# First norm's factor applied where the projection's products leave PSUM, in a fused encoder step

## The chip, the cores and the metric

One Trainium2 chip, all 8 cores, one launch. The metric is the device time of one execution in microseconds (us), taken on the slowest core; lower is better. Engines by the names of the trace: PE is TensorE (PEld its weight loads), DVE is VectorE, ACT is ScalarE, POOL is GpSimd, SP is SyncE, which here only issues DMAs.

## The reference, cut to what matters

```python
def _rmsnorm(x, g):
    y = xf * lax.rsqrt(jnp.mean(jnp.square(xf), axis=-1, keepdims=True) + EPS)
    return (y * g.astype(jnp.float32)).astype(x.dtype)
...
h = _rmsnorm(y_p, norm1_g[layer])          # (1, 2048, 1024); sample group: (1, 32, 1024)
z = h @ w_in                               # 512+512+512+8+256+256+512+16+512 columns
fq, fk, fv, fl, gq, gk, gv, gg, gr = jnp.split(z, SPLIT_IDX, axis=-1)
```

Everything is float32. Behind it come forgetting attention, gated linear attention (GLA), output projection and SwiGLU; the change touches none of these.

## The kernel before

The program has three stages with a barrier of all engines between them: `project`, `attend`, `merge_and_ffn`. The change is in `project` alone. Each core computes the keys, values and gates of all 2048 prompt tokens and the 32 new ones (this part is repeated on every core), then the queries of its own 260 tokens.

**Tiling.** Tokens stand in blocks: block 0 is the 32 new tokens, blocks 1 to 4 are 512 prompt tokens each, block 5 the core's own 260. A block of 512 comes in two halves of 256 tokens; `XS` numbers the ten pieces, i = 0 for block 0, 1 and 2 for block 1, up to 7 and 8 for block 4, and 9 for block 5. x lies turned: 128 features on the partitions, 8 groups `k` of them one behind the other along the free axis.

**A unit** is one output tile: 24 matmuls, 8 groups by 3 passes, since every float32 factor is split into a high and a low part (high·high, high·low, low·high) and multiplied as fp32r. Kinds k, f, gk, q, gq and gr come out turned (features on partitions, tokens on columns), v and gv in rows (128 tokens on partitions, 512 columns). `UNITS` lists all 79 in PE's order; a block of 512 has 15: k0 to k3, f, gk0, gk1, four v, four gv. A unit takes one of 6 PSUM banks in turn, so unit u waits until unit u-6 has been taken out.

**A piece's way in block 0 to 4 (before).** ACT loads x (`load_x`), squares it (`square`, L414); DVE sums over the groups (`sum_squares`, L541, into `ssum`); PE sums over the partitions with a matrix of ones (`total`, L653); ACT takes the root (`root`, L421), DVE the reciprocal and then x·g·inv in place, 8 instructions (`scale`, L548 and L552); ACT copies that to the high part (`high_h`, L425) and POOL subtracts for the low part (`low_h`, L385). PE waits for `h_lo` ahead of a block's first unit. The weights' high part is ACT's (`high_w`, L429), their low part a subtraction that POOL and DVE do in turn (`subtract_w`, L293).

**Out of PSUM (`out`).** Turned units by ACT (L449), rows by DVE (L561), into one of 4 stage buffers, from which SP stores them. A key unit also gives a high part (ACT, L448) and a low part (DVE, L566) in `k_parts`, two buffers deep, stored by two DMAs (L325).

**What sets the order.** No scheduler: each engine's function runs through u = 0 to 78 and, at each u, does what tables name for it (`LOAD_X_AT`, `SQUARE_AT`, `ROOT_AT`, `HIGH_AT`, `F_AT`, `GATE_AT`, `W_AT`). For blocks 3, 4 and 5 x is loaded at the first unit of the block before. Every engine works its own list in order and waits on semaphores; PE issues `total(i)` between two units, so that a late sum stops the units behind it. With F as the number of a block's first unit, `total` of the next block's first piece stands behind unit F+2.

Of the kernel before, what the change touches and what calls it, by code (L numbers as in the profile page):

```python
# [16 lines left out]
F32 = mybir.dt.float32  # L17
# [7 lines left out]
P = 128  # L25
# [87 lines left out]
def turned_units(b):  # L113
    return [("k", j, b) for j in range(4)] + [("f", 0, b)] + [("gk", j, b) for j in range(2)]
# [6 lines left out]
UNITS = (turned_units(0) + turned_units(1) + rows_units(0) + rows_units(1)  # L121
# [9 lines left out]
NSTAGE = 4  # L131
# [14 lines left out]
def norm_at(i):  # L146

    b, h, n = XS[i]
    return load_at(b) + 2 + 3 * h if b >= 2 else -1
# [5 lines left out]
HIGH_AT = {norm_at(i) + 2: i for i in range(3, NXS)}  # L155
# [3 lines left out]
W_AT = {i: 7 + i for i in range(NW1 - 7)}  # L159
# [19 lines left out]
def project(nc, d):  # L179
    with ExitStack() as ctx:  # L180
# [9 lines left out]
        with nc.sbuf_tensor("x_square", [P, 2, KD * BLK], F32) as x_square:  # L190
            pass
# [5 lines left out]
        k_parts = sb("k_parts", [P, 2, 2, BLK], F32R)  # L197
        ones = sb("ones", [P, P])
        ssum = sb("ssum", [P, 2, OWN])
        rms = sb("rms", [P, 2, OWN])  # L200
        inv = sb("inv", [P, OWN])
# [15 lines left out]
        filled, c_in = sem("filled"), sem("c_in")  # L217
# [3 lines left out]
        scaled, h_hi, h_lo = sem("scaled"), sem("h_hi"), sem("h_lo")  # L221
        w_hi, w_lo = sem("w_hi"), [sem("w_lo_pool"), sem("w_lo_dve")]
        unit_done, t_out, r_out = sem("unit_done"), sem("t_out"), sem("r_out")
        key_hi, key_lo, parts_stored = sem("key_hi"), sem("key_lo"), [sem("parts_stored0"), sem("parts_stored1")]
# [46 lines left out]

        def xs_view(i, ring):
# [18 lines left out]
        def subtract_w(e, s):  # L291
            e.wait_ge(w_hi, s + 1)
            e.tensor_tensor(w_part(s, LO), raw_w(s), w_part(s, HI).bitcast(F32), ALU.subtract).then_inc(w_lo[s % 2], 1)  # L293

        @block.sync
        def _(sp):
# [21 lines left out]
            def store_parts(u):  # L318
# [5 lines left out]
                for part, name in ((HI, "k_hi"), (LO, "k_lo")):  # L324
                    sp.dma_start(d[name][j * P:(j + 1) * P, token(b):token(b) + BLK], k_parts[:, i % 2, part].bitcast(F32))\  # L325
                        .then_inc(parts_stored[i % 2], 16)
# [20 lines left out]
            load_w(0)  # L347
            sp.dma_start(g1[:], d["norm1_g"]).then_inc(c_in, 16)
# [3 lines left out]
            for s in range(1, NW1):  # L352
                load_w(s)
# [17 lines left out]
            for i in range(2):  # L371
                sp.wait_ge(parts_stored[i], 32 * (len(KEYS) // 2))
# [6 lines left out]
        def _(pool):  # L379
# [3 lines left out]
            def low_h(i):  # L383
                pool.wait_ge(h_hi, i + 1)
                pool.tensor_tensor(xs_view(i, h_ring[LO]), xs_view(i, x_raw), xs_view(i, h_high).bitcast(F32), ALU.subtract).then_inc(h_lo, 1)  # L385

            subtract_w(pool, 0)
            low_h(0)
            subtract_w(pool, 2)
# [3 lines left out]
            low_h(1)  # L393
            subtract_w(pool, 4)
            low_h(2)
            subtract_w(pool, 6)
            for u in range(NU):
                if u in W_AT and W_AT[u] % 2 == 0:
                    subtract_w(pool, W_AT[u])
                if u in HIGH_AT:  # L400
                    low_h(HIGH_AT[u])

        @block.scalar
        def _(act):
# [7 lines left out]
            def square(i):  # L412
                act.wait_ge(x_in[i], 16)
                act.activation(xs_view(i, x_square), xs_view(i, x_raw), ACT.Square).then_inc(squared, 1)  # L414

            def root(i):
                n = XS[i][2]
                act.wait_ge(totaled, i + 1)
                if i >= 2:
                    act.wait_ge(inverted, i - 1)  # L420
                act.activation(rms[:, i % 2, 0:n], ps[:, B_NORM, 0:n], ACT.Sqrt, scale=1.0 / D, bias=eps[:]).then_inc(rooted, 1)  # L421

            def high_h(i):
                act.wait_ge(scaled, i + 1)
                act.activation(xs_view(i, h_high), xs_view(i, x_raw), ACT.Copy).then_inc(h_hi, 1)  # L425
# [5 lines left out]
            def out(u):  # L431
                kind, j, b = UNITS[u]
                if kind in ROWS_KINDS:
                    return
                act.wait_ge(unit_done, u + 1)
                if kind == "f":
                    if b:
                        act.wait_ge(logf_stored, 16 * b)
                        act.wait_ge(gate_done, 2 * b)
                    dst = zf[0:FW, 0:block_width(b)]  # L440
                else:
                    wait_stage(act, u)
                    dst = stage_of(u)
                if UNITS[u] in KEYS:
                    i = KEYS.index(UNITS[u])
                    if i >= 2:
                        act.wait_ge(parts_stored[i % 2], 32 * (i // 2))
                    act.activation(k_parts[:, i % 2, HI], bank(u), ACT.Copy).then_inc(key_hi, 1)  # L448
                act.activation(dst, bank(u), ACT.Copy, scale=SCALE if kind == "q" else 1.0).then_inc(t_out, 1)  # L449
# [40 lines left out]
            act.wait_ge(c_in, 64)  # L490
            square(0)
            high_w(0)
            root(0)
            high_w(1)
            high_h(0)
            square(1)
            high_w(2)
            root(1)
            square(2)
            high_w(3)  # L500
            high_h(1)
            root(2)
            high_w(4)
# [1498 lines left out]
```

## Time and profile before

| what | us |
|---|---|
| three runs, median | 1120.71 (1120.42 to 1177.14) |
| profiled execution, its own time | 1125.54 |
| span of its slowest core (7); fastest core (6) | 1124.0; 1106.4 |
| PE busy on core 7 | 936.1 (83% of the span) |
| DVE, ACT, POOL busy | 498.2, 355.0, 244.0 |
| mean granted TensorE clock, core 7 | 0.870 |

The page's chain of work that ended last gives no help for this stage: it is traced only near the end. The stretch to read is that up to the first barrier, about 470 us, where PE's list of 79 units sets the end; the first unit begins at 38.46 us. Idle time of another engine there costs nothing by itself; idle time of PE does.

### The profile page before, as it was taken

How to read it: one execution, taken by the hardware profiler on the slowest of the kernel's cores; microseconds unless marked ns; L12 is line 12 of the kernel's file. 1: busy time of each engine (PE TensorE's matmuls, PEld its weight loads, DVE VectorE, ACT ScalarE, POOL GpSimd, SP SyncE). 2: the span in 40 equal slices, each digit the busy share in tenths (PEclk: the TensorE clock that was granted, in tenths of full speed). 3: DMA queues.
4: the chain of work that ended last, by engine and by line, in shares of the span. 5: the costliest groups of instructions: out<-in, count | busy, mean ns of one | idle time of the engine just before them, and what ended most of it. 6: DMA issues, size and time to landing. Idle time of an engine off the chain costs nothing. (4 is left out here: it accounts for less than half of the span.)

```text
span 1124.0 us, 16095 instructions; the slowest of 8 cores (1106.4 to 1124.0 us)
## 1 busy us (share of the span) xinstructions
PE 936.1 (83%) x5528; PEld 774.4 (69%) x5528; DVE 498.2 (44%) x798; ACT 355.0 (32%) x580; POOL 244.0 (22%) x117
## 2 busy tenths in 40 slices
PE   0699998999999999704589788988893879999995
PEld 0697686677678678701257576766673869999995
DVE  2831563542640371025665435344412457777422
ACT  2522221401421431120333434233311544444431
POOL 2440021200110120133222122222000414444440
PEclk9999999999999999955686689676665889999998
DMA  9113314213213524198963545620004626556611
GB/s 291 59 31 95 118 58 150 66 68 140 85 68 104 178 76 142 46 224 194 254 176 111 122 102 143 215 48 20 20 1 133 252 83 195 174 183 225 210 54 39
DMA packets 60975, 139.18 MB, mean 124 GB/s; under 512 B 10304, under 2 KB 29520, under 8 KB 55984
## 3 DMA queue, kind: packets, MB, share of 16 engines
q1 hardware_dynamic: 58432, 127.48, 38.0%
q10 hardware_dynamic: 2464, 10.66, 3.0%
q8 instruction: 47, 0.77, 0.3%
q14 instruction: 32, 0.26, 0.1%
HBM read 108.77 MB, written 29.35 MB: 123 GB/s over the span
## 5 line engine op out<-in xcount | busy, mean ns | idle before, releaser
L1860 PE MATMUL ps_ffn<-h,wsp_n 128*128 128x260 f32 x1056 | 130.3, 286 | 4.7 <-DVE h L1807 4.6
L1860 PEld LDWEIGHTS ps_ffn<-h,wsp_n 128*128 128x128 f32 x1056 | 129.6, 190 | 5.9 <-issue 5.8
L697 PE MATMUL ps_project<-h_high,w_high 128*128 128x512 f32 (+2 forms) x320 | 118.7, 371 | 2.0 <-POOL h_low L385 2.0
L1686 POOL TENSOR_TENSOR wsp_n<-wraw_n,wsp_n 128x1024 fp32r<-128x1024 f32 (+1 forms) x34 | 88.0, 2587 | 144.2 <-ACT wsp_n L1728 144.2
L697 PE MATMUL ps_project<-h_high,w_low 128*128 128x512 f32 (+2 forms) x320 | 117.2, 366 | 0.0
L697 PE MATMUL ps_project<-h_low,w_high 128*128 128x512 f32 (+2 forms) x320 | 116.8, 365 | 0.0
L1035 POOL TENSOR_TENSOR kx<-kx,kr 128x1024 f32<-128x1024 f32 (+1 forms) x27 | 61.5, 2283 | 223.9 <-ACT kx L1088 223.9
L697 PE MATMUL ps_project<-w_high,h_high 128*128 128x512 f32 (+1 forms) x272 | 107.1, 394 | 0.0
L385 POOL TENSOR_TENSOR h_low<-x_raw,h_high 128x2048 fp32r<-128x2048 f32 (+2 forms) x10 | 42.5, 4249 | 295.6 <-ACT h_high L425 295.6
L697 PE MATMUL ps_project<-w_low,h_high 128*128 128x512 f32 (+1 forms) x272 | 106.0, 390 | 0.0
L697 PE MATMUL ps_project<-w_high,h_low 128*128 128x512 f32 (+1 forms) x272 | 106.0, 390 | 0.0
L1728 ACT ACTIVATE wsp_n<-wraw_n 128x1024 fp32r<-128x1024 f32 (+1 forms) x68 | 76.9, 1133 | 52.5 <-PE ps_ffn L1860 52.3
L1435 PE MATMUL ps_attend<-ka,qa 128*128 128x512 f32 x48 | 29.7, 619 | 56.9 <-DVE qb L1170 34.3
L697 PEld LDWEIGHTS ps_project<-h_high,w_high 128*128 128x128 f32 x320 | 68.2, 213 | 10.9 <-issue 2.5
L697 PEld LDWEIGHTS ps_project<-h_low,w_high 128*128 128x128 f32 x320 | 68.4, 214 | 8.0
L697 PEld LDWEIGHTS ps_project<-h_high,w_low 128*128 128x128 f32 x320 | 68.0, 213 | 8.1
L1686 DVE TENSOR_TENSOR wsp_n<-wraw_n,wsp_n 128x1024 fp32r<-128x1024 f32 (+1 forms) x34 | 45.6, 1345 | 53.3 <-ACT wsp_n L1728 53.3
L1467 PE MATMUL ps_attend<-pt,va 128*64 128x256 f32 (+15 forms) x256 | 55.7, 362 | 15.9 <-DVE ot L1196 15.9
L1860 PE MATMUL ps_ffn<-a,wsp_n 128*128 128x260 f32 x528 | 65.7, 285 | 0.0
L1860 PEld LDWEIGHTS ps_ffn<-a,wsp_n 128*128 128x128 f32 x528 | 64.3, 188 | 0.4
L697 PEld LDWEIGHTS ps_project<-w_high,h_high 128*128 128x128 f32 (+1 forms) x272 | 49.8, 183 | 17.7 <-issue 6.1
L1789 DVE TENSOR_TENSOR a<-act_in,a 128x260 fp32r<-128x260 f32 x22 | 52.8, 2398 | 18.0 <-ACT a L1762 17.1
(196 smaller groups left out, 1537.7 us busy)
## 6 DMA issues: line engine op xcount, KB each, us to landing
w_raw<-in_w_in SPq DMA_DIRECT2D x24, 512.0 KB, 12.5
wraw_n<-in_w_gate SPq DMA_DIRECT2D x22, 512.0 KB, 3.5
wraw_n<-in_w_up SPq DMA_DIRECT2D x22, 512.0 KB, 5.0
wraw_n<-in_w_down SPq DMA_DIRECT2D x16, 704.0 KB, 4.7
x_raw<-in_x_all ACTq DMA_DIRECT2D x8, 1024.0 KB, 8.9
cache<-in_cache_k SPq DMA_DIRECT2D x8, 1024.0 KB, 13.5
cache<-in_cache_v SPq DMA_DIRECT2D x8, 1024.0 KB, 6.9
out_new_kT<-stage SPq DMA_DIRECT2D x16, 256.0 KB, 3.3
```

Source lines behind the costliest of these rows:

```text
L385: pool.tensor_tensor(xs_view(i, h_ring[LO]), xs_view(i, x_raw), xs_view(i, h_high).bitcast(F32), ALU.subtract).then_inc(h_lo, 1)
L697: last = pe.matmul(out, lhs, rhs, start=k == 0 and m == 0, stop=k == KD - 1 and m == 2)
L1035: pool.tensor_tensor(x, x, kr[:, b:b + 1, :, 0:n].to_broadcast([P, 2, 2, n]), ALU.mult).then_inc(kx_step, 1)
L1435: pe.matmul(out, qa[:, b, rows], ka[:, b, cols], start=True, stop=False)
L1467: last = pe.matmul(ps[0:HD, B_FO, first:OP], va[:, (h // 2) % 2, key, (h % 2) * HD:(h % 2 + 1) * HD], pt[:, m % 2, base + first:base + OP] ...
L1686: return e.tensor_tensor(wsp[:, t % SPLIT, LO, 0:k], wraw[:, t % RAW, 0:k], wsp[:, t % SPLIT, HI, 0:k].bitcast(F32), ALU.subtract)
L1728: act.activation(wsp[:, t % SPLIT, HI, 0:k], wraw[:, t % RAW, 0:k], ACT.Copy).then_inc(w_hi, 1)
L1789: dve.tensor_tensor(a2[:, LO, n], act_in[:, n % 2], a2[:, HI, n].bitcast(F32), ALU.subtract).then_inc(a_lo, 1)
L1860: last = pe.matmul(bank(t), wsp[:, t % SPLIT, w, k], rhs, start=i == 0 and k == 0 and m == 0, stop=(kind != "down" or i == 1) and k == dep ...
```

## The change

x is no longer scaled by inv ahead of the products. The high part is x·g on ACT, 8 instructions each with a per-partition factor read from `g1`, and the low part is one combined instruction per group on DVE (8). The factor 1/rms is multiplied in when a unit leaves PSUM: turned units are now taken out by DVE, with `inv_row` as second input; rows units by ACT with a per-partition factor from `inv_col`. `total` issues, beside the product with ones, one narrow product (128x1) for each 128 tokens, to get the sum with the tokens on the partitions. The keys' high part now reads the stage buffer, and its low part is issued behind the next unit's `out`; `k_parts` has one buffer instead of two, the stage 3 instead of 4. All weight subtractions are POOL's. `g1` is the first load, its semaphore its own; the first units stand in a new order; squares, `total`, `W_AT` move.

```diff
-UNITS = (turned_units(0) + turned_units(1) + rows_units(0) + rows_units(1)
+UNITS = (turned_units(0)[0:2] + turned_units(1, "k") + turned_units(0)[2:5] + turned_units(1, "gk") + turned_units(0, "gk")
+         + rows_units(0) + turned_units(1, "f") + rows_units(1)
-NSTAGE = 4
+NSTAGE = 3
-    return load_at(b) + 2 + 3 * h if b >= 2 else -1
+    return load_at(b) + 4 + 3 * h if b >= 2 else -1
-HIGH_AT = {norm_at(i) + 2: i for i in range(3, NXS)}
+INVERT_AT = {norm_at(i) + 2: i for i in range(3, NXS)}
-        k_parts = sb("k_parts", [P, 2, 2, BLK], F32R)
+        k_parts = sb("k_parts", [P, 2, BLK], F32R)
...  gpsimd
+            for s in range(4):
+                subtract_w(pool, s)
...  scalar
             def square(i):
                 act.wait_ge(x_in[i], 16)
+                if i:
+                    act.wait_ge(summed, i)
+            def high_h(i):
+                slot_free(act, XS[i][0])
+                for k in range(KD):
+                    last = act.activation(hi[:, k], x[:, k], ACT.Copy, scale=g1[:, k:k + 1])
+                last.then_inc(h_hi, 1)
             def out(u):
                 if kind in ROWS_KINDS:
+                    act.wait_ge(inverted, last_xs(b) + 1)
+                    act.activation(stage_of(u), bank(u), ACT.Copy, scale=inv_col[0:rows, b % 2, j:j + 1]).then_inc(r_out, 1)
+                elif UNITS[u] in KEYS:
+                    wait_out(act, u)
+                    if i:
+                        act.wait_ge(parts_stored, 32 * i)
+                    act.activation(k_parts[:, HI], stage_of(u), ACT.Copy).then_inc(key_hi, 1)
...  vector
+            def low_h(i):
+                dve.wait_ge(h_hi, i + 1)
+                for k in range(KD):
+                    last = dve.scalar_tensor_tensor(out=lo[:, k], in0=x[:, k], scalar=g1[:, k:k + 1], in1=hi[:, k],
+                                                    op0=ALU.mult, op1=ALU.subtract)
+                last.then_inc(h_lo, 1)
             for u in range(NU):
                 if u:
                     out(u - 1)
+                if u >= 2:
+                    low_keys(u - 2)
+                if u in SQUARE_AT:
+                    low_h(SQUARE_AT[u])
+                    sum_squares(SQUARE_AT[u])
+                if u in INVERT_AT:
+                    invert(INVERT_AT[u])
...  tensor
+                last = pe.matmul(ps[:, B_NORM, 0:n], ones[:], ssum[:, 0:n], start=True, stop=True)
+                for t, rows in tiles:
+                    last = pe.matmul(ps[0:rows, B_NORM, OWN + t:OWN + t + 1], ssum[:, P * t:P * t + rows], ones[:, 0:1], start=True, stop=True)
-            for i in range(3):
-                total(i)
             for u in range(NU):
                 unit(u)
-                if u in SQUARE_AT:
-                    total(SQUARE_AT[u])
+                if u in (0, 3, 4):
+                    total({0: 0, 3: 1, 4: 2}[u])
+                if u - 1 in SQUARE_AT:
+                    total(SQUARE_AT[u - 1])
```

What this moves, on the engines that wait or are waited for. ACT in block 2, before, from the load of x for block 3 to the high part of its first piece (`k_parts` and `stage` are the taking out of keys k0 to k3, `x_square` and `h_high` those of piece 5):

```order
L410 DMA x_raw<-in_x_all 128x2048 [waits unit_done]
L410 DMA x_raw<-in_x_all 128x2048
L448 ACTIVATE k_parts<-ps_project 128x512 [waits unit_done,projected2_stored,parts_stored0]
L449 ACTIVATE stage<-ps_project 128x512
L448 ACTIVATE k_parts<-ps_project 128x512 [waits unit_done,projected3_stored,parts_stored1]
L449 ACTIVATE stage<-ps_project 128x512
L414 ACTIVATE x_square<-x_raw 128x2048 [waits x_in5]
L448 ACTIVATE k_parts<-ps_project 128x512 [waits unit_done,projected0_stored,parts_stored0]
L449 ACTIVATE stage<-ps_project 128x512
L421 ACTIVATE rms<-ps_project,eps 128x256 [waits totaled,inverted]
```

The same place on ACT after the change:

```order
L408 DMA x_raw<-in_x_all 128x2048 [waits unit_done]
L408 DMA x_raw<-in_x_all 128x2048
L446 ACTIVATE stage<-ps_project,inv_col 128x512 [waits unit_done,inverted,projected0_stored]
L452 ACTIVATE k_parts<-stage 128x512 [waits t_out,parts_stored] x4
L414 ACTIVATE x_square<-x_raw 128x2048 [waits x_in5,summed]
L420 ACTIVATE h_high<-x_raw,g 128x256 [waits unit_done]
L420 ACTIVATE h_high<-x_raw,g 128x256 x7
L428 ACTIVATE rms<-ps_project,eps 128x256 [waits totaled,inverted]
```

The square stood behind two of the block's key units; it now stands behind all four, each of whose copies waits for the parts of the key before it, and the eight `h_high` have moved from behind the root to the square.

DVE in block 2 after the change, from the taking out of k0 to that of f (`k_parts` rows are `low_keys`, `h_low` and `ssum` those of piece 5):

```order
L581 SCALAR_TENSOR_TENSOR stage<-ps_project,inv_row 128x512 [waits unit_done,inverted,projected1_stored]
L581 SCALAR_TENSOR_TENSOR stage<-ps_project,inv_row 128x512 [waits unit_done,inverted,projected2_stored]
L589 TENSOR_TENSOR k_parts<-stage,k_parts 128x512 [waits key_hi,t_out]
L581 SCALAR_TENSOR_TENSOR stage<-ps_project,inv_row 128x512 [waits unit_done,inverted,projected0_stored]
L589 TENSOR_TENSOR k_parts<-stage,k_parts 128x512 [waits key_hi,t_out]
L581 SCALAR_TENSOR_TENSOR stage<-ps_project,inv_row 128x512 [waits unit_done,inverted,projected1_stored,key_lo]
L589 TENSOR_TENSOR k_parts<-stage,k_parts 128x512 [waits key_hi,t_out]
L543 SCALAR_TENSOR_TENSOR h_low<-x_raw,g,h_high 128x256 [waits h_hi]
L543 SCALAR_TENSOR_TENSOR h_low<-x_raw,g,h_high 128x256 x7
L552 TENSOR_REDUCE ssum<-x_square 128x256 [waits squared,totaled]
L581 SCALAR_TENSOR_TENSOR zf<-ps_project,inv_row 40x512 [waits unit_done,inverted,logf_stored,gate_done]
```

A key's low part is issued behind the next unit's `out`, and `ssum` now stands behind the eight `h_low`, where before it stood alone and POOL made the low part later.

PE around the same piece after the change, from the end of the unit gk0 to the start of gk1:

```order
L720 MATMUL ps_project<-h_low,w_high 128x512
L720 MATMUL ps_project<-h_high,w_low 128x512
L678 MATMUL ps_project<-ssum,ones 128x256 [waits summed,rooted]
L680 MATMUL ps_project<-ones,ssum 128x1 x2
L720 MATMUL ps_project<-h_high,w_high 128x512 [waits w_lo,h_lo,t_out]
```

`total` of the first piece stands behind unit F+5 now, behind F+2 before, and the two narrow products are new.

## Rows read from the trace of the kernel before

**Rows 1.** Waits of PE, 36 to 470 us: us in total, times, longest
```profile
PE ps_project L653 <- DVE ssum L541: 18.6, 6, 9.7
PE ps_project L697 <- POOL h_low L385: 2.0, 1, 2.0
```

**Rows 2.** Timeline, 0 to 60 us: start, us, engine, line, what, idle before
```profile
14.29 1.28 ACT L414 ACT_TABLE_LOAD   x1 [14.29 <-DMA wg<-in_w_gate]
...
18.39 2.24 DVE L552 SCALAR_TENSOR_TENSOR x_raw<-x_raw,g,inv 128x32 f32<-128x32 f32 x8
...
24.03 2.35 POOL L293 TENSOR_TENSOR w_low<-w_raw,w_high 128x1024 fp32r<-128x1024 f32 x1 [1.68 <-ACT w_high L429]
...
28.61 1.90 ACT L414 ACTIVATE x_square<-x_raw 128x2048 f32<-128x2048 f32 x1
...
36.15 4.52 POOL L385 TENSOR_TENSOR h_low<-x_raw,h_high 128x2048 fp32r<-128x2048 f32 x1 [9.08 <-ACT h_high L425]
37.51 4.24 DVE L293 TENSOR_TENSOR w_low<-w_raw,w_high 128x1024 fp32r<-128x1024 f32 x1
...
38.46 0.59 PE L697 MATMUL ps_project<-h_high,w_high 128*128 128x32 f32 x1
...
43.52 3.25 DVE L552 SCALAR_TENSOR_TENSOR x_raw<-x_raw,g,inv 128x256 f32<-128x256 f32 x8
...
46.69 1.22 DVE L293 TENSOR_TENSOR w_low<-w_raw,w_high 128x1024 fp32r<-128x1024 f32 x1
```

**Rows 3.** Timeline of DVE, 240 to 300 us: rows units taken out, one a unit
```profile
246.89 0.69 DVE L561 COPY stage<-ps_project 128x512 f32<-128x512 f32 x1 [4.04 <-PE ps_project L697]
252.33 0.69 DVE L561 COPY stage<-ps_project 128x512 f32<-128x512 f32 x1 [4.75 <-PE ps_project L697]
```

**Rows 4.** Timeline of PE, at 73, 172 and 192 us
```profile
73.10 0.63 PE L697 MATMUL ps_project<-h_high,w_high 128*128 128x512 f32 x1
...
172.26 0.47 PE L697 MATMUL ps_project<-h_high,w_high 128*128 128x512 f32 x1 [1.97 <-POOL h_low L385]
...
192.29 0.67 PE L653 MATMUL ps_project<-ssum,ones 128*128 128x256 f32 x2 [1.82 <-DVE ssum L541]
192.63 0.56 PE L697 MATMUL ps_project<-h_high,w_high 128*128 128x512 f32 x1
```

**Rows 5.** Stretches: length, busy us (x count) by engine, PEclk, DMA
```profile
174.00:176.00 2.00, 2.00 (x6) 1.51 (x6) 0.00 (x0) 0.00 (x0) 0.00 (x0) 0.50 0.94 321
...
372.00:376.00 4.00, 4.00 (x12) 3.11 (x12) 2.37 (x3) 1.34 (x2) 0.00 (x0) 0.61 0.57 221
```

**Rows 6.** Groups with shapes apart, 0 to 471 us: busy us, mean ns
```profile
L541 DVE TENSOR_REDUCE ssum<-x_square 128x256 f32<-128x2048 f32 x8 | 30.0, 3748 | 32.5 <-ACT x_square L414 32.5
...
L449 ACT ACTIVATE stage<-ps_project 128x512 f32<-128x512 f32 x24 | 14.2, 593 | 12.6 <-PE ps_project L697 12.6
...
L566 DVE TENSOR_TENSOR k_parts<-stage,k_parts 128x512 fp32r<-128x512 f32 x16 | 10.9, 688 | 37.0 <-ACT stage L449 37.0
...
L478 ACT ACTIVATE pos<-ps_project,bg 128x512 f32<-128x512 f32 x8 | 5.5, 690 | 51.5 <-DVE neg L603 51.5
```

**Rows 7.** Groups of PEld with shapes apart, whole span
```profile
L697 PEld LDWEIGHTS ps_project<-h_low,w_high 128*128 128x128 f32 x320 | 68.4, 214 | 8.0
...
L1520 PEld LDWEIGHTS ps_attend<-qx,st 128*128 128x128 f32 x136 | 24.9, 229 | 0.9 <-issue 0.5
```

**Rows 8.** Timeline of ACT, 440 to 512 us: two instructions back to back
```profile
444.07 0.39 ACT L449 ACTIVATE stage<-ps_project 128x260 f32<-128x260 f32 x1 [17.70 <-PE ps_project L697]
444.36 1.05 ACT L429 ACTIVATE w_high<-w_raw 128x1024 fp32r<-128x1024 f32 x1
```

**Rows 9.** DMA issues of 192 to 195 us: KB each, median us to landing
```profile
scratch_k_lo<-k_parts SPq DMA_DIRECT2D x1, 256.0 KB, 2.8
```

**Rows 10.** DMA issues of 358 to 366 us, where w loads lie in the queue
```profile
scratch_k_lo<-k_parts SPq DMA_DIRECT2D x1, 256.0 KB, 5.2
```

**Rows 11.** DMA issues of 0 to 60 us
```profile
x_raw<-in_x_all ACTq DMA_DIRECT2D x2, 1024.0 KB, 8.6
```

More of the change, by code:

```diff
@@ L189, in project @@
         wf = (wf_high, sb("wf_low", [P, KD, FW], F32R))
-        with nc.sbuf_tensor("x_square", [P, 2, KD * BLK], F32) as x_square:
-            pass
+        x_square = sb("x_square", [P, KD * OWN])
         h_high = sb("h_high", [P, 2, KD * BLK], F32R)
@@ L215, in project @@
         ps = psum("ps_project")
[L217 removed]
+        filled, g1_in, c_in = sem("filled"), sem("g1_in"), sem("c_in")
         x_in = [sem(f"x_in{i}") for i in range(NXS)]
@@ L270, in bank, with square_view, last_xs, col_tiles @@
             return ps[0:rows, u % RING, 0:cols]
+        def square_view(i):
+            n = XS[i][2]
+            return x_square[:, 0:KD * n].rearrange("p (k t) -> p k t", k=KD)
+        def last_xs(b):
+            return max(i for i in range(NXS) if XS[i][0] == b)
+        def col_tiles(i):
+            b, h, n = XS[i]
+            return [] if b == OWNB else [(0, NEW)] if b == TAIL else [(0, P), (1, P)]
         def xs_view(i, ring):
@@ L345, in store_gate @@
                 sp.dma_start(d["gsum"][g * P:(g + 1) * P, token(b):token(b) + n], pos[:, 0:n]).then_inc(g_stored, 16)
-            load_w(0)
-            sp.dma_start(g1[:], d["norm1_g"]).then_inc(c_in, 16)
+            sp.dma_start(g1[:], d["norm1_g"]).then_inc(g1_in, 16)
+            for s in range(NW1):
+                load_w(s)
             sp.dma_start(bg[:], d["b_gate2"]).then_inc(c_in, 16)
@@ L392, in _ @@
             pool.memset(unreset[:, 0:BLK:P], 0.0).then_inc(filled, 1)
[L393 to L401, printed above, removed]
+            for s in range(4, len(WAVES)):
+                subtract_w(pool, s)
         @block.scalar
@@ L489, in _ @@
             act.wait_ge(filled, 2)
-            act.wait_ge(c_in, 64)
+            act.wait_ge(g1_in, 16)
             square(0)
+            high_h(0)
             high_w(0)
+            square(1)
+            high_h(1)
+            high_w(1)
             root(0)
-            high_w(1)
-            high_h(0)
-            square(1)
+            square(2)
+            high_h(2)
             high_w(2)
+            high_w(3)
             root(1)
-            square(2)
-            high_w(3)
-            high_h(1)
+            high_w(4)
             root(2)
-            high_w(4)
             high_w(5)
-            high_h(2)
             high_w(6)
+            act.wait_ge(c_in, 48)
             for u in range(NU):
@@ L652, in total @@
                     pe.wait_ge(rooted, i)
-                pe.matmul(ps[:, B_NORM, 0:n], ones[:], ssum[:, i % 2, 0:n], start=True, stop=True).then_inc(totaled, 1)
-            def wait_w(s):
-                pe.wait_ge(w_lo[s % 2], s // 2 + 1)
+                last = pe.matmul(ps[:, B_NORM, 0:n], ones[:], ssum[:, 0:n], start=True, stop=True)
+                for t, rows in tiles:
+                    last = pe.matmul(ps[0:rows, B_NORM, OWN + t:OWN + t + 1], ssum[:, P * t:P * t + rows], ones[:, 0:1], start=True, stop=True)
+                last.then_inc(totaled, 1)
             def h_turned(b, part, k):
```

158 lines of the change are left out of this document (73 added, 85 removed).

## The prediction, made before the changed kernel was run

> **What bounds the kernel now.** First the waits of PE over the projection [rows 1]: behind its first matmul PE stands still for a sum `ssum` five times (18.6 less the first 9.7, that is 8.9 us) and once for `h_low` (2.0). So from 38.46 us [rows 2] to the stage's end near 470 us PE is the bound but for 10.9 us, and no other engine's load counts, only when it hands PE its sums and parts. Second the timeline of the start [rows 2], which shows what the first 38.46 us are spent on. Third PE's timeline around two of the gaps [rows 4] and the clock behind them [rows 5]. The stages behind the barrier are not touched: what the projection gains or loses, the whole gains or loses.
>
> A unit of 512 columns lasts 5.44 us (252.33 less 246.89 [rows 3]); one of 32 columns goes by its 24 weight loads of 0.214 us, 5.1 us [rows 7].
>
> **Term a, the start: -10.1 us.** Before, 14.29 us pass until the four small loads, queued behind w0, are in [rows 2]. Now only `g1` is asked for, first in its queue. No row shows such a load alone; I take it as in at 4.0 us (2 to 8.6, when a 1 MB piece of x lands [rows 11]). ACT: table 1.28, the small square, eight small `h_high`, to 7.4. DVE: eight small `h_low` and the sum, to 9.5. Half a block of x and w0 share the engines; both in by about 9.5 (1.5 for the issue and 8.6 [rows 11], less the queue's share), so `high_w(0)` ends at 10, POOL's subtraction (2.35 [rows 2]) at 12.5, unit 0 at 17.7.
>
> The chain to the first unit of block 1 is longer, as it needs both halves' low parts. `high_h` is now eight instructions of 256 columns. Back to back, one of 260 starts 0.29 us before the next [rows 8]; one with a per-partition operand takes 0.10 more than one without (690 against 593 ns [rows 6]); so 8 x 0.39, 3.2 us. `h_low` on DVE is 3.25, as L552, also a combined instruction with two inputs in SBUF [rows 2].
> - square(1) 10.0 to 11.9 (1.90 [rows 2]); high_h(1) to 15.0; high_w(1) to 16.0.
> - low_h(1) from 15.1. POOL's subtraction 1 begins at 16.1 and it is here that DVE pays: its subtraction at 37.51 took 4.24 us and ended 1.08 after POOL's `h_low` (36.15 + 4.52 = 40.67); alone it takes 1.22 [rows 2]. So a DVE instruction with two inputs in SBUF stands still while POOL's runs. low_h(1) ends at 15.1 + 3.25 + 2.35, near 20.8.
> - sum(1) (3.75 [rows 6]), behind the small reciprocals: 25.1. square(2) waits for it, since `x_square` is one buffer: 27.1; high_h(2) 30.3.
> - low_h(2) runs beside POOL's subtractions 2 and 3, at 31.3 and 33.7: 30.3 + 3.25 + 4.7, near 38.4 us.
>
> The four units of block 1 start at 38.5 us, with only units 0 and 1 (10.25 us) done before. Gain: 38.4 + 10.25 - 38.5 = 10.1. If POOL's subtractions do not hold these short instructions, the start is 33.7 and the gain 14.9; with a late g1 or w0 it is 7. The trace of eight small ones (2.24 us beside POOL, 18.39 [rows 2]) does not settle it; I go by the row nearest in kind.
>
> The Trainium skill ("GPSIMD Engine Reference", specifications) says that GpSimd's way to SBUF is shared with VectorE and that VectorE instructions with two SBUF inputs contend for it. That agrees with the row at 37.51, and by it the new `low_h` is held while L552 was held only once.
>
> **Term b, PE's gaps of before: -10.9 us** [rows 1]. They go as such; what is late in their place is term d.
>
> **Term c, `total` itself: +8.1 us.** Each narrow product loads `ssum` as weights, in float32 twice, as L653 is recorded x2 [rows 4]: 2 x 0.23 us [rows 7], so 0.92 for the two of a piece. Eight pieces give 7.4 (that of block 0 falls into idle time). Two ordinary ones, of pieces 1 and 2, move from ahead of the units to between them: 192.63 less 192.29, 0.34 each [rows 4]. Bounds: 2 (the loads hide) to 10.
>
> **Term d, new gaps: +34.5 us.** E is the end of unit F+3, the last key of a block whose first unit is F.
> 1. k_parts has one buffer. DVE issues a key's low part behind the next unit's `out`. For the key before the last: `out` of k3 begins 0.4 behind E, takes 0.7, the low part 0.7 [rows 6]: E+1.8. SP issues two DMAs, the second lands 2.8 us later [rows 9]: E+5.1. Only then ACT makes k3's high part.
> 2. The square of the next block's first half stands behind it on ACT: E+5.6 to E+7.5. high_h 3.2: E+10.7. low_h on DVE, with the hand-over: E+14.1. Sum 3.75 and the hand-over: E+17.9. PE reaches `total` two units after E, at E+10.9. Gap 7.0; in blocks 2 and 3, 14.0.
> 3. In block 4 SP also loads w between the key stores, and a k_lo then takes 5.2 us [rows 10]. The lateness adds up over three keys, and the chain ends near E+21. Gap 10 (7 to 12).
> 4. Second halves (two): the square waits for ACT's `gate_abs`, that for PE's gate product behind unit F+6. Resumed at t, PE does 1.3 of `total`, the unit, 1.6 of lost clock (term e) and the gate product, to t+8.9; DVE's 0.75 and ACT's 0.69 on it end near t+10.5; then 1.9 + 3.2 + 3.4 + 3.9 to t+22.9; PE is there at t+19.8. Gap 3.1 each.
> 5. Pieces 3 and 4, under rows units: `out` 1.0 behind the unit's end, then 1.9 + 3.2 + 3.4 + 3.8, 13.3, against two units, 10.9, for piece 3 plus a gate product of 0.5: gaps 1.9 and 2.4.
>
> Sum 14.0 + 10 + 6.2 + 4.3 = 34.5. Bounds: if the parts never hold ACT, pieces 5, 7 and 9 have gaps as piece 4, 17.7 in all; with k_lo at 4 us everywhere, 39.
>
> **Term e, the clock: +6.8 us.** Two of the six gaps (1.97 before 172.26, and that before 372) were followed by a fall to the lower level: granted 0.50, that is 1.2 GHz, in 174 to 176, and 0.61 on the mean over 372 to 376 [rows 5], each costing 1.6 us (0.39 x 4); the 1.82 before 192.29 [rows 4] was followed by none. With a stretch of 0.63 us matmuls at 73 us [rows 4], which costs 1.2, the trace holds 4.4 us of it. Now seven gaps are about 2.4 us or longer (term d's but for piece 3's, and the idle 14 us ahead of block 1), longer than the shortest that paid: 7 x 1.6 = 11.2. Bounds: one gap in three followed by a fall, -1, to climbs that cost 1.9 us, +9.
>
> The Trainium skill ("TensorE: Matmul & The Clock Gate", part 1) has the lower clock as the resting state, released by activity, which would make every long gap pay. By it the sum is the one below; by the share of gaps that the trace shows with a fall it would be some 7 us less, 1142.
>
> **Edits at nothing.** Turned units out by DVE with `inv_row`, rows out by ACT with a factor: 0.7 us each, six banks, 5.4 us a unit. The reciprocals (`INVERT_AT`) end some six units ahead of use; in block 1 `out(0)` comes near 62 us and PE needs it at 64.5: without that cover each us late is a us lost. All weight subtractions on POOL: 2.4 to 3.4 a piece against one unit's 5.4, idle otherwise; they cost in term a alone. Three stage buffers: a store lands in 3 us, the slot comes back after 16. c_in is waited for ahead of unit 8.
>
> **Sum.** -10.1 - 10.9 + 8.1 + 34.5 + 6.8 = +28.4. Profiled execution: 1125.5 + 28 = 1154. The median of the runs is 4.8 lower, 1120.7 + 28.4 = **1149**, 2.5% slower. A measurement of this kernel tells about 2% (22 us) from no change.
>
> **Rivals.**
> - *The key parts do not hold ACT* (stores land sooner, or the copies run ahead). For: k_lo lands in 2.8 us in quiet. Against: DVE's order alone puts it behind the next unit. Term d 17.7, three falls fewer (-4.8): +6.8, 1127, not slower by 2%. It turns at the store: if k3's high part starts under 1 us behind E, the gaps are gone.
> - *Cheap gaps.* The clock falls no oftener than before (0), narrow products hidden (2), the short DVE instructions not held (-14.9): -14.9 - 10.9 + 2 + 34.5 + 0 = +11, 1132. For: four of six gaps had no fall. Against: those were short.
> - *The change does what it is shaped for*: sums come before PE does. one fall for three (-2.8): -14.9 - 10.9 + 8.1 - 2.8 = -20.5, 1100; with cheap products -26, 1094. For: `total` stands one unit later. Against: every row of term d.
> - *Longer chains*: k_lo at 4 us or more everywhere (39), climbs of 3 us (+9), products 10, start 7: -7 - 10.9 + 10 + 39 + 9 = +40, 1161.
>
> **How the numbers follow.** Forecast 0.52, longer chains 0.12, cheap gaps 0.16, parts don't hold 0.13, works as shaped 0.07. The forecast's own error is some 8 us and it lies 6 us over the bound of 2%, so about one in five of it falls below; the two middle rivals do wholly. Slower by over 2%: 0.42 + 0.12 = 0.54; faster by over 2%, somewhat over half of "works as shaped": 0.04; within: 0.42. The range leaves out "works as shaped" and the upper half of "longer chains", and takes in both middle rivals with some error below: 1117 to 1160.
>
> **What would show it.** In the new profile: PE's first matmul at 12 to 15 us; a gap of some 14 us up to 38 us; VectorE's `h_low` at 0.4 us each, but two or three at over 2 beside POOL; waits of PE at `total` on `ssum` eight times, three of 7 us or more right behind the units gk0 (piece 9: behind gk0 too); k3's `k_parts` copy on ACT some 5 us behind the unit's end; granted clock under 1 behind those gaps; the stage's end near 498 us. The forecast is wrong if PE waits at `total` under 15 us in all, or if the four units of block 1 start before 33 us.

## The result, and the profile after

The changed kernel takes 1162.8 us (median of 4 runs) against 1120.6: ratio 1.0365 [1.0331, 1.0398]. It is slower, as forecast, but by 42 us, not by 28, and so outside the range. The profiled execution took 1164.4 us; its span is 1162.8, set by core 5. In some executions of any of these kernels part of the cores runs slower at a lower clock; a ratio here leaves out those, so it can rest on fewer runs than the median beside it.

First the granted clock of the cores, then the waits of PE on core 7, one of six cores that are alike, and on core 5:

```profile
core 5: 1162.8 us, clock 0.846
...
core 6: 1133.6 us, clock 0.870
core 7: 1154.8 us, clock 0.853
```

Waits of PE in the projection, core 7 (us in total, times, longest us):

```profile
PE ps_project L678 <- DVE ssum L552: 31.3, 7, 8.8
PE ps_project L720 <- POOL w_low L305: 14.0, 2, 13.8
PE ps_project L720 <- DVE h_low L543: 13.0, 1, 13.0
```

These answer to [rows 1]: the 10.9 us of waits are gone, and 31.3 at `total` have come (37.3, the longest 10.3, on core 5). The seven of core 7 are, for pieces 3 to 9: 0.78, 4.47, 6.03, 2.61, 6.04, 2.57 and 8.79; the forecast had 1.9, 2.4, 7.0, 3.1, 7.0, 3.1 and 10. The 13.8 are the start, up to unit 0.

The start, by the timelines of ACT, DVE and POOL of core 7 (answering to [rows 2]):

```profile
9.95 1.06 ACT L437 ACTIVATE w_high<-w_raw 128x1024 fp32r<-128x1024 f32 x1 [2.78 <-DMA w_raw<-in_w_in]
11.02 1.91 ACT L414 ACTIVATE x_square<-x_raw 128x2048 f32<-128x2048 f32 x1
12.84 3.28 ACT L420 ACTIVATE h_high<-x_raw,g 128x256 fp32r<-128x256 f32 x8
```
```profile
16.22 5.36 DVE L543 SCALAR_TENSOR_TENSOR h_low<-x_raw,g,h_high 128x256 fp32r<-128x256 f32 x8 [7.07 <-ACT h_high L420]
...
21.78 3.62 DVE L552 TENSOR_REDUCE ssum<-x_square 128x256 f32<-128x2048 f32 x1
30.69 7.43 DVE L543 SCALAR_TENSOR_TENSOR h_low<-x_raw,g,h_high 128x256 fp32r<-128x256 f32 x8 [5.29 <-ACT h_high L420]
```
```profile
31.68 4.97 POOL L305 TENSOR_TENSOR w_low<-w_raw,w_high 128x1024 fp32r<-128x1024 f32 x2 [11.97 <-ACT w_high L437]
```

The second `low_h` takes 7.43 us beside two subtractions of POOL; block 1 then starts at 38.27 us.

A gap at `total` (piece 5; of the units, k2 ends at 187.69, k3 at 193.26 and f at 198.82), by the timelines of ACT, DVE and PE:

```profile
193.04 0.63 ACT L452 ACTIVATE k_parts<-stage 128x512 fp32r<-128x512 f32 x1 [3.71 <-DMA scratch_k_lo<-k_parts]
197.84 0.63 ACT L452 ACTIVATE k_parts<-stage 128x512 fp32r<-128x512 f32 x1 [4.17 <-DMA scratch_k_lo<-k_parts]
198.38 1.90 ACT L414 ACTIVATE x_square<-x_raw 128x2048 f32<-128x2048 f32 x1
200.19 3.29 ACT L420 ACTIVATE h_high<-x_raw,g 128x256 fp32r<-128x256 f32 x8
```
```profile
203.59 3.26 DVE L543 SCALAR_TENSOR_TENSOR h_low<-x_raw,g,h_high 128x256 fp32r<-128x256 f32 x8 [8.56 <-ACT h_high L420]
206.76 3.58 DVE L552 TENSOR_REDUCE ssum<-x_square 128x256 f32<-128x2048 f32 x1
```
```profile
210.60 1.19 PE L678 MATMUL ps_project<-ssum,ones 128*128 128x256 f32 x2 [6.03 <-DVE ssum L552]
211.59 0.85 PE L680 MATMUL ps_project<-ones,ssum 128*128 128x1 f32 x4
212.30 0.77 PE L720 MATMUL ps_project<-h_high,w_high 128*128 128x512 f32 x1
```

ACT copies k3's part 4.6 us behind that unit's end, held by the store; square, high parts, low parts and sum stand in a row behind it, and PE waits 6.03 us. It resumes at half clock: the two lines of `total` take 1.7 us (212.30 less 210.60), against 0.94 at the full clock (234.24 to 235.18).

Two more differences show in no wait. Here are PE's matmuls of 512 columns at the full clock in the kernel before and then in the changed one, on core 7:

```profile
274.66 0.39 PE L697 MATMUL ps_project<-h_low,w_high 128*128 128x512 f32 x1
...
275.80 0.39 PE L697 MATMUL ps_project<-h_high,w_high 128*128 128x512 f32 x1
```
```profile
274.80 0.39 PE L720 MATMUL ps_project<-h_high,w_low 128*128 128x512 f32 x1
...
275.96 0.39 PE L720 MATMUL ps_project<-h_low,w_high 128*128 128x512 f32 x1
```

Five steps take 1.14 us before and 1.16 after. Over all of the stage the mean spacing at the full clock is 0.2277 us before and 0.2326 after, on every core, in turned units, where h is the moving operand, and in rows units, where w is, alike (the f units, of 40 weight columns, take 0.231 in both kernels). The second difference shows in stretches of the stage on cores 5 and 7 (columns as in [rows 5], the engines in the order PE, PEld, DVE, ACT, POOL):

```profile
440.00:460.00 20.00, 20.00 (x74) 15.62 (x73) 5.79 (x4) 7.30 (x10) 7.02 (x3) 0.81 0.11 41
```
```profile
440.00:460.00 20.00, 20.00 (x87) 16.21 (x87) 5.82 (x4) 9.00 (x12) 8.49 (x4) 1.00 0.36 116
```

The first is core 5: granted 0.81, which lies between the two levels, without a pause of PE, 74 matmuls where core 7 does 87. Cores 4 and 5 stay so from 428 us to the stage's end and reach it at 514 and 515 us, the other six at 499 to 503 (before: 466 to 471). Behind the stage, every core of both kernels needs 635 to 655 us.

The clock also falls twice where nothing waits, while PE runs units of 32 columns. The first of the two, on core 7, with the units of 512 columns behind it in the third line:

```profile
65.00:67.60 2.60, 2.60 (x25) 2.56 (x23) 2.28 (x2) 0.53 (x1) 2.60 (x2) 1.00 0.01 4
68.00:72.00 4.00, 4.00 (x21) 4.00 (x20) 0.00 (x0) 0.00 (x0) 4.00 (x3) 0.50 0.65 159
74.20:78.00 3.80, 3.80 (x10) 3.02 (x10) 0.46 (x1) 0.00 (x0) 2.09 (x1) 0.50 0.74 204
```

The ledger of the stage on core 7, sorted from all rows of PE's timeline by the spacing of their starts (us; idle time counted so comes out a few us above the waits listed above):

```
                                            before   after   change  forecast
idle up to block 1 (term a)                  36.6     26.8    -9.8    -10.1
units of 32 columns                          32.6     25.7    -6.9      0
idle behind 36-38 us (terms b, d)            13.0     35.4   +22.4    +23.6
total and gate products (term c)             12.2     20.1    +7.9     +8.1
matmuls of 512 columns, over the full rate    7.6     19.8   +12.2     +6.8
the full rate itself, 1386 x 0.0049                           +6.8      0
end of the stage                            469.7    502.2   +32.5    +28.4
```

### The profile page after: what moved, and what is told of

It reads as the page before. It is cut to its first block and busy times, and to the rows that moved or that the text cites. A ratio compares the mean times of both kernels' runs of the same rounds, so it can differ in the third digit from the quotient of the medians.

```text
span 1162.8 us, 16306 instructions; the slowest of 8 cores (1133.6 to 1162.8 us)
## 1 busy us (share of the span) xinstructions
PE 952.7 (82%) x5562; PEld 784.9 (68%) x5562; DVE 469.6 (40%) x806; ACT 381.1 (33%) x654; POOL 227.7 (20%) x119
## 5 line engine op out<-in xcount | busy, mean ns | idle before, releaser
L720 PE MATMUL ps_project<-h_high,w_high 128*128 128x512 f32 (+2 forms) x320 | 121.4, 379 | 26.5 <-POOL w_low L305 13.5
L305 POOL TENSOR_TENSOR w_low<-w_raw,w_high 128x1024 fp32r<-128x1024 f32 x24 | 57.8, 2425 | 417.5 <-ACT w_high L437 417.4
L720 PE MATMUL ps_project<-h_low,w_high 128*128 128x512 f32 (+2 forms) x320 | 120.0, 375 | 0.0
L720 PE MATMUL ps_project<-w_high,h_high 128*128 128x512 f32 (+1 forms) x272 | 112.9, 415 | 0.0
L720 PE MATMUL ps_project<-w_low,h_high 128*128 128x512 f32 (+1 forms) x272 | 111.9, 412 | 0.0
L720 PE MATMUL ps_project<-w_high,h_low 128*128 128x512 f32 (+1 forms) x272 | 111.6, 410 | 0.0
L581 DVE SCALAR_TENSOR_TENSOR stage<-ps_project,inv_row 128x512 f32<-128x512 f32 (+2 forms) x40 | 21.7, 547 | 163.5 <-PE ps_project L720 159.8
L720 PEld LDWEIGHTS ps_project<-w_high,h_high 128*128 128x128 f32 (+1 forms) x272 | 52.9, 194 | 20.8 <-issue 7.7
L1491 PE MATMUL ps_attend<-pt,va 128*64 128x256 f32 (+15 forms) x256 | 52.8, 347 | 16.8 <-DVE ot L1220 16.8
L543 DVE SCALAR_TENSOR_TENSOR h_low<-x_raw,g,h_high 128x256 fp32r<-128x256 f32 (+2 forms) x80 | 37.0, 534 | 69.4 <-ACT h_high L420 69.4
```

The source lines that it names most:

```text
L543: last = dve.scalar_tensor_tensor(out=lo[:, k], in0=x[:, k], scalar=g1[:, k:k + 1], in1=hi[:, k], op0=ALU.mult, op1=ALU.subtract)
L581: dve.scalar_tensor_tensor(out=dst, in0=bank(u), scalar=SCALE if kind == "q" else 1.0, in1=inv_row[0:rows, b % 2, 0:n], op0=ALU.mult, op1= ...
L720: last = pe.matmul(out, lhs, rhs, start=k == 0 and m == 0, stop=k == KD - 1 and m == 2)
L1491: last = pe.matmul(ps[0:HD, B_FO, first:OP], va[:, (h // 2) % 2, key, (h % 2) * HD:(h % 2 + 1) * HD], pt[:, m % 2, base + first:base + OP] ...
```

## The experiments

Each ran beside the kernel before; E is the stage's end over the cores. Medians and ratios are of whole times.

**Place of the buffers.** `x_square` allocated behind `ones` instead of ahead of `h_high`:

```diff
-        x_square = sb("x_square", [P, KD * OWN])
         h_high = sb("h_high", [P, 2, KD * BLK], F32R)
...
         ones = sb("ones", [P, P])
+        x_square = sb("x_square", [P, KD * OWN])
```


> The changed kernel with the buffer of the squares laid behind ones, so that h_high and h_low have the addresses of the kernel before. Theory A, the place of h_high and h_low in SBUF lengthens each matmul of 512 columns from 0.228 to 0.2325 us: the pitch goes back to 0.228, a unit to 5.45 us, and the time falls by 62 units x 0.13 = 8 us, to about 1154 (ratio to the kernel before 1.030). Theory B, the lengthening comes from what the other engines do in this order: the pitch stays at 0.2325 and the time at 1163 (1.037).

Measured: spacing at the full clock 0.227 to 0.229, as theory A has it, but 1173.8 us, ratio 1.0425 [1.0393, 1.0456]. All eight cores show stretches at 0.81 (E 503 to 524), where the spacing is 0.263. So neither theory had the time.

```diff
-        x_square = sb("x_square", [P, KD * OWN])
+        x_square = sb("x_square", [P, KD * OWN + 96])
```


> The changed kernel with 384 bytes a partition added to the buffer of the squares, so that h_high and h_low lie 8704 instead of 8320 bytes behind their place in the kernel before, which leaves their start a multiple of 512 bytes, as before. Theory A, that start sets the pitch of the columns (0.2325 against 0.2277 us a matmul): the pitch in stretches at the full clock is 0.227 to 0.229, a stage without a stretch at the granted clock of 0.81 ends 6 to 7 us earlier, at 493 to 496. Theory B, the pitch goes by the distance itself or by the order of the buffers: it stays at 0.2325 and the end at 499 to 503. The whole time is 1154 by A and 1161 by B, each up to 12 more where a pair of cores falls to 0.81.

Measured: 0.227 to 0.229 again, 1178.2 us, ratio 1.0485 [1.0454, 1.0516], every core at 0.81 for some 160 us from 171 to 175 or from 219 us on (cores 2 and 3 again from 434), E 502 to 520. The pitch is as theory A has it; the time is above both theories. Two stretches on its core 2:

```profile
130.00:150.00 20.00, 18.95 (x83) 14.67 (x82) 10.20 (x13) 10.56 (x20) 0.00 (x0) 1.00 0.04 14
180.00:200.00 20.00, 20.00 (x78) 14.47 (x77) 2.58 (x4) 5.04 (x8) 0.00 (x0) 0.81 0.40 119
```

The other way round, in the kernel before, ahead of `x_square` and `h_high`:

```diff
+        shift = sb("shift", [P, 32])
```


> The kernel before with an unused buffer of 128 bytes a partition ahead of h_high and h_low. Theory A, their start modulo 512 bytes sets the pitch: 0.2325 instead of 0.2277 us a matmul, the stage ends some 1440 x 0.0048 = 7 us later, at 473 to 478, and the time is 1127 (ratio 1.006). Theory B: pitch and time as before. In both no core shows 0.81 in the stage if that clock hangs on what the change does; if it is chance it may come here too.

Measured: 0.2325 on every core, E 472 to 477, 1128.4 us, ratio 1.0059 [1.0034, 1.0084]; no core at 0.81. 128 unused bytes make the kernel before 0.6% slower. Distances of 128 and 8320 bytes slow TensorE and 0 and 8704 don't. A multiple of 256 or of 512 bytes fits all four; which of them, these runs don't tell.

**The chain ahead of total.** ScalarE's part of it moved ahead of the copy of the unit before:

```diff
+                if u in SQUARE_AT:
+                    square(SQUARE_AT[u])
+                    high_h(SQUARE_AT[u])
                 if u:
                     out(u - 1)
...
-                if u in SQUARE_AT:
-                    square(SQUARE_AT[u])
-                    high_h(SQUARE_AT[u])
```


> The changed kernel with ScalarE's square and high parts of a piece issued ahead of the copy of the unit before, so that the copy's wait for the store of the key parts does not hold them. Theory A, the hold makes the long waits at total: those of pieces 5, 7 and 9 (4.5, 6.0 and up to 15 us to the next unit) shrink to about 3, TensorE waits some 20 us at total instead of 37, and with fewer falls of the clock the time is 1143 to 1148. Theory B, VectorE's chain low_h and then the sum sets the waits by itself: 37 us of waits stay, and the time is 1163.

Measured: 1146.5 us (median of 10 runs, 1130.1 to 1201.1), ratio 1.0097 [1.0057, 1.0136]. The ratio rests on the four runs of 1130 to 1140 us and so shows this kernel at its best; the profiled one, 1149.7 us, has three pairs of cores at 0.81. E is 477 to 486 on cores 0 and 1, which have no stretch at 0.81. Core 0's waits:

```profile
PE ps_project L678 <- DVE ssum L552: 13.5, 6, 2.9
```

Less than the 20 expected: of core 0's 32.4 us 19 are gone. Pieces 5, 7 and 9, behind the keys, lose 5.8, 4.4 and 5.5 us (7.43 to 1.62, 6.01 to 1.65, 8.48 to 2.95), pieces 3 and 4, where no key part is copied, 3.2 together, and 6 and 8 nothing. The edit passes by the whole copy, not by the wait for the store alone, so the hold by the stores made at most 16 of the 19. Besides that, VectorE's sum ahead of its low parts:

```diff
-                    low_h(SQUARE_AT[u])
                     sum_squares(SQUARE_AT[u])
+                    low_h(SQUARE_AT[u])
```


> As the run before, and VectorE's sum of a piece ahead of its low parts. Theory A, the waits at total are the chain square, high_h, low_h, sum: with the sum done 6 us after the square's start and total 11 us behind it, no wait at total is left, the 37 us go, and with them the half-rate matmuls behind them (15 us over full rate to about 7): time 1163 - 37 - 8 = 1118, within 8 us. Theory B, the waits are given back elsewhere (TensorE then waits for the low parts at the first unit of a block, or for banks of PSUM): time 1140 to 1160. Whether cores 4 and 5 still show the granted clock of 0.81 in the stage's end is read from the stretch 440 to 480 us.

Measured: median 1113.6 us of four runs, ratio 0.9812 [0.9777, 0.9847], which rests on the two of 1104. No wait at `total` is left (core 2, E 450.9):

```profile
PE ps_project L720 <- POOL w_low L305: 13.9, 2, 13.7
PE ps_project L720 <- DVE h_low L543: 13.0, 1, 13.0
```

Cores 2 to 5 end at 450 to 453, 49 us earlier than in the changed kernel; cores 0, 1, 6 and 7 at 469 to 473, as they run at 0.81 from some 85 to 245 us. So such a stretch costs 16 to 23 us. Theory A holds in its mechanism, and B falls; the 1104 lie 6 us below the range that A gave.

The same chain left as it is, but started a unit earlier:

```diff
-    return load_at(b) + 4 + 3 * h if b >= 2 else -1
+    return load_at(b) + 3 + 3 * h if b >= 2 else -1
...
-ROOT_AT = {norm_at(i) + 1: i for i in range(3, NXS)}
+ROOT_AT = {norm_at(i) + 2: i for i in range(3, NXS)}
...
-                if u - 1 in SQUARE_AT:
-                    total(SQUARE_AT[u - 1])
+                if u - 2 in SQUARE_AT:
+                    total(SQUARE_AT[u - 2])
```
(`INVERT_AT` goes up by one too.)

> The changed kernel with each piece's square, high parts, low parts and sum one unit earlier and root and inversion as before, so that total of a piece comes two units behind its square instead of one (orders within ScalarE and VectorE, buffers and their places unchanged). Theory A, the loss is the due time of total: a chain of 12 to 21 us against two units' 11 us; with one unit more (5.6 us) every wait at total shrinks by 5.6 us or goes, 32 to 37 us of waits become 5 to 12, half-rate matmuls fall with them, and the stage ends at 468 to 478 instead of 499 to 503: time 1128 to 1136. Theory B, the key parts' store holds the chain at whatever unit it starts: 25 us and more of waits stay, time 1150 or more. The stretches at the granted clock of 0.81 go with the waits if they are their consequence.

Measured: no core of the profiled execution (1132.4 us) at 0.81, E 470 to 478, waits on core 7:

```profile
PE ps_project L678 <- DVE ssum L552: 11.5, 5, 4.1
```

The median of the 11 runs is 1143.0 us; the ratio, 1.0075 [1.0041, 1.0109], rests on the five of 1124.9 to 1139.8. The runs spread with the clock of their lowest core: 1124.9 us at 0.861, 1131.1 to 1139.8 at 0.840 to 0.855, 1143.0 to 1145.3 at 0.828 to 0.833, 1149.4 and 1153.0 at 0.824 and 0.822, 1191.6 at 0.757. One number of units, the distance from square to `total`, was worth 20 us by the medians and some 30 by the profiled executions.

**The start.** POOL's wait ahead of its third subtraction:

```diff
             for s in range(4):
+                if s == 2:
+                    pool.wait_ge(h_lo, 3)
                 subtract_w(pool, s)
```


> The changed kernel with POOL's weight subtraction 2 held until the low parts of piece 2 are written, so that nothing of POOL lies beside VectorE's second low_h. Theory A, POOL's subtractions stretch that low_h from 5.35 to 7.43 us and the one before: block 1's first unit starts at 34 to 36 us instead of 37.7 and the time falls by 2 to 3 us, to 1160. Theory B, low_h is long for another reason: the start stays at 37.7 and the time at 1163.

Measured: block 1 starts at 33.6 to 34.8 us. On DVE:

```profile
30.79 3.25 DVE L545 SCALAR_TENSOR_TENSOR h_low<-x_raw,g,h_high 128x256 fp32r<-128x256 f32 x8 [5.29 <-ACT h_high L422]
```

7.43 have become 3.25: theory A holds of the start, and the two cores without a stretch at 0.81 end at 495 and 499. The time (1172.3, ratio 1.0382 [1.0316, 1.0449]) did not follow; in the profiled execution three of the four pairs run at 0.81 for some 160 us each.

```diff
-UNITS = (turned_units(0)[0:2] + turned_units(1, "k") + turned_units(0)[2:5] + turned_units(1, "gk") + turned_units(0, "gk")
+UNITS = (turned_units(0) + turned_units(1, "k") + turned_units(1, "gk")
```


> The changed kernel with block 0's seven turned units in one piece at the start again, as in the kernel before (block 1's f stays behind block 0's rows). Theory A, the new order of units is worth some 10 us, since 256 columns of block 0 no longer stand between the wait for weights and block 1 and five of its units run at the full clock: block 1's first unit of 512 columns starts at 55 to 65 us instead of 38, and the stage ends 8 to 13 us later, at 509 to 515 on cores without 0.81. Theory B, the order is worth nothing, since the same waits return: end at 499 to 504.

Measured: 1191.8 us (median of four; the kernel before 1123.0), block 1 from 67 to 69 us, E 514 to 538, but with all cores at 0.81 from some 183 to 347 us, cores 4 and 5 again from 368 us on. Taken to 0.2325 us a matmul by the number of those at 0.81, cores 0, 2 and 6 end at 507, 499 and 504 and all eight at 499 to 509, where the changed kernel has 499 to 503. By that the order is worth little. But the correction comes out too low, since a slower TensorE also waits less for its sums (25 to 28 us at `total` against 31 to 33): made in the run before this one, it gives 488 to 490 for cores 0, 1, 6 and 7, where the two cores that need none end at 495 and 499. With those 7 us added the order is worth some 10, as theory A has it. So the run does not tell the two theories apart. Some of what the new order saves in waits and small units is lost again in the falls of the clock at 68 and 92 us.

**All together.** The two moves, the 384 bytes, and at the start:

```diff
             sum_squares(0)
-            low_h(1)
-            invert(0)
             sum_squares(1)
+            low_h(1)
+            invert(0)
...
+                if u == 0:
+                    total(0)
                 unit(u)
-                if u in (0, 3, 4):
-                    total({0: 0, 3: 1, 4: 2}[u])
+                if u in (2, 4):
+                    total({2: 1, 4: 2}[u])
```


> The changed kernel with ScalarE's square and high parts and VectorE's sum ahead (as in the run with both ahead), h_high on a multiple of 512 bytes, and at the start VectorE's sum of piece 1 ahead of its low parts, total of piece 0 ahead of unit 0 and that of piece 1 behind unit 2. Theory A, the start's chain loses the sum's 3.6 us and the wait of square(2) behind low_h(1): block 1's first unit starts at 27 to 31 us instead of 37.7, and the stage ends 7 to 10 us (start) and 6 to 7 us (pitch) before the 450 to 453 us of that run, at 434 to 440 on cores without 0.81: time 1088 to 1092 (ratio 0.97). Theory B, the weights of unit 2 come no earlier (POOL's subtraction 2 ends after low_h(2)), and block 1 starts at 33 or later: end at 441 or later, 1095.

Measured: 1093.3 us, ratio 0.9736 [0.9706, 0.9765], E 434 to 440, block 1 from 29.0 to 31.1 us, no core at 0.81. This is the fastest version. Its start on DVE:

```profile
13.27 3.72 DVE L552 TENSOR_REDUCE ssum<-x_square 128x256 f32<-128x2048 f32 x1 [4.56 <-ACT x_square L414]
16.91 5.35 DVE L543 SCALAR_TENSOR_TENSOR h_low<-x_raw,g,h_high 128x256 fp32r<-128x256 f32 x8
...
22.66 7.44 DVE L543 SCALAR_TENSOR_TENSOR h_low<-x_raw,g,h_high 128x256 fp32r<-128x256 f32 x8
```

Two parts of it undone, one at a time. First the sum behind `low_h` in the loop:

> The kernel of the best run so far with one thing undone: VectorE's sum of a piece again behind its low parts. Theory A: waits at total of about 13 us in 6 or 7 places (2 to 3 each) come back, as in the run with ScalarE alone ahead, with the falls to half clock behind some of them; a core without 0.81 ends its stage 14 to 20 us later, at 449 to 458; and if the waits are what brings the stretches at 0.81, some pairs of cores show them: time 1105 to 1125. Theory B, the stretches at 0.81 came from the start or from chance: none here, time 1104 to 1108.

Measured: 1133.9 us, ratio 1.0094 [1.0067, 1.0120]; waits of 17.6 us behind 36 us (core 0) instead of none; E 466 to 479 (466 and 473 on cores 0 and 1, which have no stretch at 0.81); cores 2 to 7 at 0.81 for some 160 us. The waits, the falls and the 0.81 come as theory A has them, but the time is above either theory's: one swapped pair of lines costs 3.7% against the run before.

> The kernel of the best run so far with one thing undone: the 384 bytes behind the squares left out, so that h_high starts 128 bytes past a multiple of 512. Theory A: 0.2325 us a matmul, the stage ends 6 to 7 us later, at 440 to 447, time 1098 to 1101 (ratio 0.979), and no 0.81, since there are no waits. Theory B, the place matters only where VectorE and ScalarE collide with TensorE as they do in the changed kernel: no difference, 1093.

Measured: ratio 0.9758 [0.9736, 0.9781], 1098.2 us. Spacing 0.2325; E 444 to 446 on four cores, 461 to 464 on the four that run at 0.81 from some 90 to 240 us. Theory A's price is confirmed, its "no 0.81" is not.

```diff
-                for t, rows in tiles:
+                for t, rows in tiles + tiles:
```


> The kernel of the best run so far with the narrow products of total (128x1) issued twice. Theory A, my forecast of 0.92 us for the narrow products of a piece holds: each piece of 256 takes 0.9 us more, the stage ends 8 us later, at 442 to 448. Theory B, they cost what their spacing in the trace shows, some 0.3 to 0.4 us a piece at the full clock: the stage ends 3 to 4 us later, at 437 to 444, and the time rises by 3.

Measured: E 438 to 442 against 434 to 440. On core 7 the spacings of the narrow products sum to 6.6 us instead of 3.0: 0.4 us a piece at the full clock, theory B. The time (two runs, 1094.7 and 1110.0) says nothing. In the second, cores 4 and 5 have a mean clock of 0.850 where the others have 0.864 to 0.877.

## Why the direction was right and the size wrong

- **Term a** came out at -9.8 against -10.1, each step of the chain within 1.3 us, and the cause of the long `low_h` holds: [rows 2] had shown DVE's subtraction held by POOL, and with POOL waiting it takes 3.25 us. The Trainium skill ("GPSIMD Engine Reference", specifications) has VectorE contend with GpSimd when it reads two inputs from SBUF; the runs agree, 7.43 against 3.25. What I left out is that the units of 32 columns behind block 1 start at the full clock: k2 and gk0 take 2.6 and 2.7 us instead of the 5.1 of [rows 7], k3 and gk1, in which the clock falls, 4.9 and 3.9, and f 1.6 in both kernels. In all the ledger has -6.9.
- **Terms b and d** are +22.4 against +23.6. The gap of piece 5 is 6.03 for a forecast 7.0; that of piece 4 is 4.47 for 2.4. PE waits at `total` seven times, not eight. Both causes were the right ones: ScalarE's work behind copies that the stores hold (ScalarE ahead takes 19 us away, of which the hold itself is at most 16) and VectorE's order (the rest).
- **Term c** is +7.9 against +8.1, by luck: a piece's narrow products cost 0.4 us at the full clock, not 0.92, and 4.4 us for all nine here, where some run at half clock; `total`'s own products rise by 1.7 us, not 0.7; and 1.7 more are the gate products, which the term did not have (all by the spacing of their rows over the whole stage).
- **Term e, the step that failed in the sum**: +6.8 forecast, +12.2 measured. The count of gaps that pay was right, all seven. By the Trainium skill ("TensorE: Matmul & The Clock Gate", part 1) every long gap would pay, and the trace agrees: each of the seven of 2.57 us and more did. Two sizes were wrong. A gap costs 1.2 to 2.7 us over the full rate, 2.1 on the mean, where the term took 1.6. And there are nine stretches at the lower level, 1.2 GHz: in two more the clock falls at 68 and 92 us among units of 32 columns, with no wait before, and costs the matmuls of 512 columns behind them 1.9 and 1.8 us. The term asked only for waits.
- **A premise that failed**: "a unit of 512 columns lasts 5.44 us". It lasts 5.57, since a new buffer moved `h_high` and `h_low` by 8320 bytes. I had read the buffers for what fits and who waits, not for where the others come to lie. +6.8 us.
- **Not foreseen: the stretches at 0.81.** The sum gives +32.5 for a core without them. The slowest core of the profiled execution has one, 13 us. The last 10 of the 42 us are put down to them, but that is not shown, as only one of the timed runs has a trace. Of the other two that the ratio rests on, the one of 1161.3 us has a core at a mean clock of 0.834, below the 0.853 of core 7, which has no stretch; the one of 1160.2 us has its lowest core at 0.851 and so need not have any. Part of the 10 us stays open: behind the stage a core needs 635 to 655 us, and 503 with 655 is already 1158.

Of the rivals, longer chains came nearest in time (1161), for the wrong reasons: products and chains were as in the forecast. "Works as shaped" fell as a forecast of this kernel, but is what it does once each sum is ready when `total` is due: 1104, and 1093 with the rest.

## What to carry to other kernels

When a step is made one link longer (here low parts before the sum), count its chain against the distance in units to the wait on the engine that is the bound, and put ahead, on each engine, the link that this wait needs. When a buffer is added, pad it so that those TensorE reads keep their place modulo 512 bytes, as the 384 bytes do here. Price a pause by what follows it as well: a pause of 4.5 us here cost 2.5 more at half clock, and with several of them came the long stretches at 0.81.

## What the runs showed that was not expected

- TensorE's spacing of 512-column matmuls goes by where `h_high` and `h_low` lie: 0.2273 to 0.2279 us at their old place or 8704 bytes behind, 0.2323 to 0.2327 at 128 or 8320 behind, in all fourteen traces. Rows units, whose moving operand w kept its place, slow down as much as turned ones (0.2268 to 0.2326), so it is not the moving operand's place alone.
- A granted clock of 0.81 (0.263 us a matmul, at either place) begins 1 to 9 us behind TensorE's return from 1.2 GHz and comes to the two cores of a pair (0 and 1, 2 and 3, ...) within 0.3 us by their own traces. Where the stage does not cut it off it ends 156 to 164 us after its start, falls to 1.2 GHz within it included, while TensorE goes on working as before. The traces of the kernel before (with the shifted one, two) and of the fastest version did not show it; the changed kernel and the six others with 13 us and more of waits at `total` did, on one to four pairs; the one with waits cut to 11.5 us had none in its trace, though its runs spread. It is not bound to waits alone: two kernels without any had two pairs each, one of them the fastest version less its 384 bytes. Nor is it sure that the kernel before is free of it: one of its timed runs, 1151.4 us, has cores 0 and 1 at mean clocks of 0.838 and 0.854 and the other six at 0.873 to 0.886, and no trace. What brings it and what selects the pair is open.
- Quicker matmuls did not help where waits stayed: with the buffers in place but the gaps left, all eight cores fell to 0.81, and the time rose by 1.2%, from 1.0365 to 1.0485.
